# Interleaving the input x with the first weight units, and moving its sum of squares from GpSimd to ScalarE and VectorE

### What does this kernel compute?

```python
hn = _rmsnorm(h, norm1_g[layer])     # t * rsqrt(mean(t * t) + eps) * g, over the 2048 features
proj = hn @ w_in[layer]
q, k, v, u = jnp.split(proj, [ATTN_WIDTH, 2 * ATTN_WIDTH, 3 * ATTN_WIDTH], axis=-1)
attn_out = _dilated_attention_mixer(q, k, v, cos, sin)
ssm_out = _s5_mixer(u, a_re[layer], a_im[layer], log_dt[layer], b_re[layer], ...)
```

### What does the change do?

SyncE now issues chunk j of x just ahead of weight unit j, for j = 0 to 3. ScalarE makes `x_hi` of chunk j, then `weights_hi` of unit j, then squares chunk j of `residual` with one activation of 128x1024 into a free part of `projections`; after unit 3 it issues the 11 loads that stood before the stage. VectorE makes `x_lo` of chunk j, then `weights_lo` of unit j; after unit 3 it adds the squares together: three additions of 128x1024, one of 128x512 and one of 128x256, each waiting for the one before. GpSimd does no arithmetic on x; it waits for `stat_in`, now signalled by VectorE, and goes on with the memory tokens. TensorE waits for one more semaphore (`ones_set`) ahead of the statistics.

```diff
@@ sync
-            for n in range(4):
-                sp.dma_start(H[:, 4 * n:4 * n + 4, :], A["x"][:, 4 * n:4 * n + 4, :]).then_inc(x_in[n], 16)
...
+                        if g is in_u and b() == 0 and j < 4:
+                            sp.dma_start(H[:, 4 * j:4 * j + 4, :], A["x"][:, 4 * j:4 * j + 4, :]).then_inc(x_in[j], 16)
                         wait(sp, lo_done, b(SLOTS, SLOTS * g.first + j - RING + 1))
@@ tensor
                     if b() == 0 and j == 4:
+                        pe.wait_ge(ones_set, 1)
                         statistics((stat_in, 1), True)
@@ scalar
-            for n in range(4):
-                act.wait_ge(x_in[n], 16)
-                for k in range(4 * n, 4 * n + 4):
-                    ins = act.activation(XH[:, k, :], H[:, k, :], ACT.Copy, scale=vec("norm1", k, 1))
-                ins.then_inc(xh_done, 1)
-            act.dma_start(ident[:, :], A["ident"]).then_inc(tabs_in, 16)
...
+            def upper_and_x(g, b, j):
+                if b() == 0 and j < 4:
+                    act.wait_ge(x_in[j], 16)
+                    for k in range(4 * j, 4 * j + 4):
+                        ins = act.activation(XH[:, k, :], H[:, k, :], ACT.Copy, scale=vec("norm1", k, 1))
+                    ins.then_inc(xh_done, 1)
+                upper(g, b, j)
+                if b() == 0 and j < 4:
+                    t = slice(4 * j, 4 * j + 4)
+                    act.activation(x_squares[:, t, :], H[:, t, :], ACT.Square).then_inc(x_sq, 1)
+                if b() == 0 and j == 3:
+                    tables_started()
@@ vector
-            for n in range(4):
-                dve.wait_ge(x_in[n], 16)
-                dve.wait_ge(xh_done, n + 1)
...
+            def lower_and_x(g, b, j):
+                if b() == 0 and j < 4:
+                    dve.wait_ge(x_in[j], 16)
+                    dve.wait_ge(xh_done, j + 1)
+                    for k in range(4 * j, 4 * j + 4):
+                        ins = dve.scalar_tensor_tensor(XL[:, k, :], H[:, k, :], vec("norm1", k, 1), XH[:, k, :].bitcast(f32),
+                                                       ALU.mult, ALU.subtract)
+                    ins.then_inc(xl_done, 1)
+                lower(g, b, j)
+                if b() == 0 and j == 3:
+                    x_summed()
+
+            def x_summed():
+                first = x_squares[:, 0:4, :]
+                for n in range(1, 4):
+                    dve.wait_ge(x_sq, n + 1)
+                    tt(first, first, x_squares[:, 4 * n:4 * n + 4, :], ALU.add)
+                tt(first[:, 0:2, :], first[:, 0:2, :], first[:, 2:4, :], ALU.add)
+                dve.tensor_tensor(acc[:, 0, :], first[:, 0, :], first[:, 1, :], ALU.add).then_inc(stat_in, 1)
@@ gpsimd
-            for n in range(4):
-                pool.wait_ge(x_in[n], 16)
-                sum_chunk(H[:, 4 * n:4 * n + 4, :], acc[:, 0, :], n > 0)
-
-            pool.memset(small[:, 23, 0:1], 0.0).then_inc(stat_in, 1)
+            pool.memset(small[:, 23, 8:9], 0.0).then_inc(ones_set, 1)
+            pool.wait_ge(stat_in, 1)
```

More of the change, by code:

```diff
@@ L191, in program @@
         squares = view(wk, 3072, [4, T])
+        x_squares = ZP[:, 8:24, :]
         mem_stage = [view(wk, 3072, [2, T]), view(wk, 3584, [2, T])]
@@ L278, in program @@
         pre_hi, pre_lo, up_sq, up_hi = sem("pre_hi"), sem("pre_lo"), sem("up_sq"), sem("up_hi")
-        up_lo = sem("up_lo")
+        up_lo, x_sq = sem("up_lo"), sem("x_sq")
+        ones_set = sem("ones_set")
         block = ctx.enter_context(nc.Block())
@@ L702, in _, with tables_started @@
             act.wait_ge(vecs_in, 16)
-            for n in range(4):
-                act.wait_ge(x_in[n], 16)
-                for k in range(4 * n, 4 * n + 4):
-                    ins = act.activation(XH[:, k, :], H[:, k, :], ACT.Copy, scale=vec("norm1", k, 1))
-                ins.then_inc(xh_done, 1)
-            act.dma_start(ident[:, :], A["ident"]).then_inc(tabs_in, 16)
[L709 to L714, removed]
-            for n in range(4):
-                act.dma_start(mem_raw[n], A["mem"][:, 4 * n:4 * n + 4, :]).then_inc(mem_in[n], 16)
+            def upper_and_x(g, b, j):
[10 more added lines that the diff above has]
+                    tables_started()
+            def tables_started():
+                act.dma_start(ident[:, :], A["ident"]).then_inc(tabs_in, 16)
+                act.dma_start(rotate[:, :], A["rotate1"]).then_inc(tabs_in, 16)
+                act.dma_start(steps[:, :], A["steps"]).then_inc(tabs_in, 16)
+                act.dma_start(cos_sin[:, :, :], A["cos_sin"]).then_inc(tabs_in, 16)
+                act.dma_start(masks[:, :, :], A["masks1"]).then_inc(tabs_in, 16)
+                for n in range(2):
+                    act.dma_start(b_raw[n], A[("b_re", "b_im")[n]]).then_inc(b_in, 16)
+                for n in range(4):
+                    act.dma_start(mem_raw[n], A["mem"][:, 4 * n:4 * n + 4, :]).then_inc(mem_in[n], 16)
             def in_u_events(slot, b):
@@ L835, in mem_stats @@
                 root(1, bank_s[:, 0, :], rms[:, 1, :], bank_a[:, 0, 0:2], rms_col[:, 1, :])
-            late = stream(act, in_u, upper, None, in_u_events)
+            late = stream(act, in_u, upper_and_x, None, in_u_events)
             late = stream(act, in_qk, upper, late, qk_events, tail=qk_tail)
@@ L1412, in last_down_events @@
                     residual(ffn1[2][1], b, slot, "mix_pre", 8)
-            late = stream(dve, in_u, lower, None, in_u_events)
+            late = stream(dve, in_u, lower_and_x, None, in_u_events)
             late = stream(dve, in_qk, lower, late, qk_events, tail=qk_tail)
```

### Where does the old version spend its time?

One profiled execution on the slowest core, in us unless ns is written; L12 is line 12 of the kernel. 1 busy time (PEld: TensorE's weight loads), 2 busy tenths in 40 slices (PEclk: granted clock), 3 DMA queues, 4 the chain that ended last, 5 costly groups with the idle time before them and its releaser, 6 DMA issues.

```text
span 3399.2 us, 67239 instructions
## 1 busy us (share of the span) xinstructions
PE 3279.3 (96%) x26280; PEld 3212.2 (94%) x26280; DVE 2136.7 (63%) x2409; ACT 1530.1 (45%) x1885; POOL 532.6 (16%) x511
## 2 busy tenths in 40 slices
PE   5999999999999999899999999999997999999997
PEld 5898889999999999899999999999997999999997
DVE  7788887755555555857865666455556655555555
ACT  3444445454334344337753556444333333333342
POOL 5343443300000000703430000000014000000002
PEclk9999999999999999999999999999998999999999
DMA  6444444655555555555555444555553455555553
GB/s 212 151 154 147 156 142 143 193 184 167 194 184 180 176 182 171 162 193 173 167 195 179 154 149 161 178 174 174 181 173 118 161 186 178 187 180 186 180 185 124
DMA packets 169036, 580.49 MB, mean 171 GB/s; under 512 B 19072, under 2 KB 20864, under 8 KB 168896
## 3 DMA queue, kind: packets, MB, share of 16 engines
q1 hardware_dynamic: 160272, 558.16, 49.8%
q0 software_dynamic: 3408, 10.75, 0.9%
q10 hardware_dynamic: 5216, 9.64, 0.8%
HBM read 571.13 MB, written 7.34 MB: 170 GB/s over the span
## 4 chain that ended last, share of the span: by engine, by line
PE 87%; DVE 9%; issue 2%; ACT 2%; DMA 0%; ACTq 0%; DVEq 0%; POOL 0%; POOLq 0%; SPq 0%
PE gemm_psum L326 26%; PE gemm_psum L327 26%; PE gemm_psum L328 26%; DVE weights_lo L1104 3%; PE gemm_psum L320 1%; PE gemm_psum L321 1%; PE gemm_psum L322 1%; PE bank_b L338 1%; ACT weights_hi L688 1%; DVE projections L1375 0%; DVE x_lo L1127 0%; PE bank_s L570 0%; PE bank_b L591 0%; PE bank_s L602 0%; DVE late L1217 0%
## 5 line engine op out<-in xcount | busy, mean ns | idle before, releaser
L1104 DVE TENSOR_TENSOR weights_lo<-weights,weights_hi 128x1024 fp32r<-128x1024 f32 (+2 forms) x1104 | 1349.9, 1236 | 968.6 <-ACT weights_hi L688 962.6
L688 ACT ACTIVATE weights_hi<-weights 128x1024 fp32r<-128x1024 f32 (+2 forms) x1104 | 1109.9, 1018 | 1427.0 <-PE gemm_psum L328 1262.3
L326 PE MATMUL gemm_psum<-x_hi,weights_hi 128*128 128x256 f32 x5120 | 1467.4, 287 | 68.3 <-DVE weights_lo L1104 41.7
L327 PE MATMUL gemm_psum<-x_lo,weights_hi 128*128 128x256 f32 x5120 | 1455.9, 284 | 0.0
L328 PE MATMUL gemm_psum<-x_hi,weights_lo 128*128 128x256 f32 x5120 | 1455.5, 284 | 0.0
L326 PEld LDWEIGHTS gemm_psum<-x_hi,weights_hi 128*128 128x128 f32 x5120 | 985.2, 192 | 81.0 <-issue 37.4
L327 PEld LDWEIGHTS gemm_psum<-x_lo,weights_hi 128*128 128x128 f32 x5120 | 985.3, 192 | 0.8
L328 PEld LDWEIGHTS gemm_psum<-x_hi,weights_lo 128*128 128x128 f32 x5120 | 985.1, 192 | 0.0
L326 PE MATMUL gemm_psum<-u_hi,weights_hi 128*128 128x256 f32 x2880 | 826.0, 287 | 17.6 <-DVE weights_lo L1104 15.2
L327 PE MATMUL gemm_psum<-u_lo,weights_hi 128*128 128x256 f32 x2880 | 816.2, 283 | 0.0
L328 PE MATMUL gemm_psum<-u_hi,weights_lo 128*128 128x256 f32 x2880 | 816.1, 283 | 0.0
(11 more groups left out here) (338 smaller groups left out, 2553.6 us busy)
## 6 DMA issues: line engine op xcount, KB each, us to landing
weights<-in_w_branch SPq DMA_DIRECT2D x192, 512.0 KB, 3.3
weights<-in_w_gu SPq DMA_DIRECT2D x176, 512.0 KB, 3.4
weights<-in_w_up SPq DMA_DIRECT2D x128, 512.0 KB, 3.5
weights<-in_w_down SPq DMA_DIRECT2D x128, 512.0 KB, 3.3
weights<-in_w_dn SPq DMA_DIRECT2D x64, 512.0 KB, 3.3
weights<-in_w_in_qk SPq DMA_DIRECT2D x32, 512.0 KB, 3.3
weights<-in_w_mem_k SPq DMA_DIRECT2D x32, 512.0 KB, 3.5
weights<-in_w_mem_v SPq DMA_DIRECT2D x32, 512.0 KB, 3.4
```

Source lines behind the costliest of these rows:

```text
L326: pe.matmul(o, wh, xh[:, kk, :], start=first, stop=False)
L327: pe.matmul(o, wh, xl[:, kk, :], start=False, stop=False)
L688: act.activation(HI[:, j % RING, 0:g.kt * GC], RAW[:, j % RING, 0:g.kt * GC], ACT.Copy)\
L1104: dve.tensor_tensor(LO[:, j % RING, cols], RAW[:, j % RING, cols], HI[:, j % RING, cols].bitcast(f32), ALU.subtract).then_inc(lo_done, 1)
```

### What were the times without the change?

| what | before |
|---|---|
| median of the timed runs | 3398.64 us |
| span of the profiled execution, first to last instruction | 3399.2 us |
| TensorE busy with matmuls | 3279.3 us (96%) |
| VectorE busy | 2136.7 us (63%) |
| ScalarE busy | 1530.1 us (45%) |
| GpSimd busy | 532.6 us (16%) |
| mean granted TensorE clock | 0.989 of full speed |

### What happened to the run time?

Run time stayed within half a per cent, down by 0.14%.

The changed kernel takes 3394.54 us (median of 21 runs, 3392.59 to 3397.77), the kernel before, timed beside it, 3399.28 us (21 runs, 3397.61 to 3400.97). The ratio is 0.9986, with a 95% interval of 0.998 to 0.9993: 4.7 us faster. The forecast was 3394.5 us, 4.1 under a base of 3398.64; the base has come out 0.64 higher and the gain 0.6 larger, so that the two figures agree to 0.04 us is chance.

The account below looks back on a forecast made before the run. The prediction took VectorE's delivery of unit 9 as the bound. An earlier `ssm_params` start (-6.0 us) plus carried-over collision (+1.9) gave -4.1 us, from 3398.6 to 3394.5 us; the 8-in-10 range was 3389.5 to 3399.5.

Parts of the forecast that it names:

- What bounds the start: Start of kernel: VectorE's delivery of unit 9 counts, not TensorE's first matmul; VectorE works without real pause to 67.2 us.
- T, -6.0 us: The moment VectorE starts `ssm_params`: forecast 27.9 us instead of 33.89, 6.0 us earlier.
- rival B: ScalarE, opening units: Square changes the activation table, +3.6 us, 3402.2 us; 4% for the full switching.
- Loads cost nothing, and GpSimd starts at T: The 11 later loads cost nothing; GpSimd's memory work waits only for `stat_in`, so starts when VectorE starts `ssm_params`.
- The carried-over collision, +1.9 us: GpSimd's memory work slows VectorE after `ssm_params` start instead of before: 1.9 us paid later, bounds 0 and 2.7.
- Unit 9 at 63.2: TensorE: unit 9's first matmul at 63.2 us instead of 67.26, after a gap of some 4 us.
- The base of the sum: Starting time for the forecast: profiled execution 3399.2 us, median taken as 0.6 less, 3398.6 us.
- TensorE's margin: TensorE before unit 8: the lower clock after some 8 us idle costs nothing, with 3 us of margin.
- C: Rival, TensorE at the start: the early start is kept, 16 us faster, 3382.6 us; 4%.
- A: Rival, VectorE's opening: GpSimd was not what slowed VectorE, so +2.9 us, 3401.5 us; 6%.
- D: Rival, GpSimd's memory work beside VectorE's small linked operations: collision shrinks by up to 4 us, -8.1, 3390.5 us; 11%.

### Why was the prediction right, and where its steps were not?

- *What bounds the start*: right, and shown from both sides. With interleaving alone the first matmul moves by 13 us and the time by nothing that its interval shows; with the squares alone it moves by 8.4 us and the time by 4.2.
- *T, -6.0 us*: 6.95 measured. 0.58 of the surplus is the first chunk of x, which landed at 5.80 in this execution (6.38 in the other) and which the change didn't touch; the rest is ScalarE's pace of 3.51 (7.09 to 10.60) for 3.54 and an offset to `x_lo` of 0.25 that is shorter from the second chunk on. The price of `x_lo` was right: 476 to 485 ns each for all 16, against a median of 942. The added sums took 4.84 us (22.10 to 26.94) for 4.9. There is no table load between Copy and Square, and a Square of 128x1024 takes 1.04 us, with the next activation starting 0.95 behind it: rival B is out. The loads show no drain either: the first starts at 5.80, takes 1.28, and the first `x_hi` starts at 7.09; the one at 29.30 follows an activation that ends at 29.28, takes 1.28, and the next activation starts at 30.59. The Trainium skill (ScalarE: Activation LUTs, what ACT_TABLE_LOAD costs) puts a switch to another set at about 2.66 us with its drain; these rows show about 1.3.
- *Loads cost nothing, and GpSimd starts at T*: this step missed. The tokens landed at 30.41, 3.5 us behind T, since their loads were issued behind seven others and behind the last high parts. So `ssm_params` took 2.9 us, not 7.5, unit 4 was ready at 31, not 37.4, and the collision fell later, on `ssm_input` and the six large operations. I had forecast unit 8's low part to start near 53.3; it started at 47.63. The sum was not hurt, and that was luck: the step did not foresee it. The run with those loads first shows that an early start of the sums would have cost the same (unit 9 at 61.35).
- *The carried-over collision, +1.9 us*: from the start of `ssm_params` to unit 9's first matmul it took 33.37 us before and 34.68 after, +1.3, inside the bounds of 0 and 2.7. But it is not what the term says. The 1.9 us ahead of `ssm_params` were read rightly: with the sums late that much goes (7.49 to 5.59). Behind it VectorE's work grew by only 0.7 us (31.80 to 32.49), as the whole collision shrank from 12.3 to 11.2; the other 0.6 are waits, 0.92 for ScalarE ahead of unit 5, which I did not name, against 0.30. So the term was too large by 1.2 us as a collision, and an unnamed wait made up for half of that.
- *Unit 9 at 63.2*: 61.62 in the profile, 0.58 of the difference from the landing of x. The forecast of -4.1 us stands against -4.7 of the medians; the profiled pair moved by 7.7, with the surplus told above.
- *The base of the sum*: I set the span of 3399.2 against the median of the times as if both measured the same. 1.7 us lie around a span, so that execution was 2.3 us slower than the median of three, not 0.6. It did no harm, because the sum is a difference.
- *TensorE's margin*: right. Its idle time until unit 4 came in two pieces (1.62 and 2.97 us) instead of one of 8, the gap ahead of unit 9 was 7.67 us instead of some 4, and unit 9 waited for VectorE, not for the clock. One reading was weaker than it looks: the pace of 0.21 us in the earlier trace rows lies in a stretch with a granted clock of 1.00 (28.30 to 33.00), so those rows do not show what a pause does. The changed kernel does: behind the pause of 2.97 us the granted clock is 0.50, the lower of the two levels (31.14 to 35.30).
- *Rivals*: C is out (with interleaving alone unit 9 moves by 0.4 us). A is out by the 16 equal durations. D, that the sums beside VectorE's small linked operations cost less, is out by the run with the loads first, where they do lie beside them: `ssm_params` take 8.3 us instead of 2.9, and unit 9 is the same. The collision as a whole did shrink, by about 1.1 us of the 4 that D allowed.

### What carries over to other kernels?

Find the delivery from which the bound engine never waits again, and count the work of the engine that makes it; an earlier first matmul before that point turns one long wait into several, as long as the bound engine still ends up waiting. A side job on GpSimd is not free when VectorE has work without a pause on SBUF operands: moving both of its sums to ScalarE and VectorE, the second into VectorE's waits, gave 15.9 us here, of which the change took 4.7. Before a side job is put off, look at what stands behind it in its engine's own program.

### What did the hardware show that I had not expected?

- The collision shows in quanta. VectorE's 128x1024 operation with two SBUF inputs takes 1.22 us alone and beside GpSimd's additions of 128x256 often 1.63; the longest low parts in the kernel before took 2.91, beside GpSimd's squares of 128x1024 (1.9 to 2.8 us). An operation of 128x32 that takes 0.18 took up to 1.77. That looks like waiting for a whole operation of the other engine, not like a slower stream. The Trainium skill (SBUF — State Buffer, on the engine and DMA sides) says that the loser of the shared port pair is blocked for the whole instruction; these durations agree, but no run here tells a lock from another form of taking turns.
- In the changed kernel the collision's cost did not depend on its place: unit 9 at 61.62 with GpSimd's sums from 30.4 to 59.4, at 61.35 with them from 27.3 to 51.7. Where VectorE gets waits in their stead, less of it reaches unit 9: 7.2 us of 12.3 in the kernel before.
- The clock after one and the same pause of 4.15 us differed between executions (0.51 and 0.69 over the 5.3 and 5.5 us behind it), worth about 1.5 us between the two profiles: enough to make a pair of profiles disagree with a pair of medians.
